# Opening pairs of six dense stages with eight products, input sums on GpSimd, gate loads issued by ScalarE

**Profile.** The page is one execution under the profiler, slowest core; times in us unless marked ns, Lnnn a source line. Parts: engine busy times, 40 slices in busy tenths (PEclk is TensorE's granted clock), DMA queues, the critical chain, the costliest instruction groups (busy, mean ns, idle before and its releaser), DMA issues. The chain is left out here.

```text
span 3636.9 us, 78894 instructions
## 1 busy us (share of the span) xinstructions
PE 3377.4 (93%) x31522; PEld 3180.7 (87%) x31522; DVE 2433.3 (67%) x4186; ACT 1493.2 (41%) x2808; POOL 426.9 (12%) x576
## 2 busy tenths in 40 slices
PE   5999999888899979999999999998898998999999
PEld 5999998768877879999999998987697886999998
DVE  7949687644654557959787697865454554589593
ACT  5535444342233334535454354433413333355353
POOL 0101003300122200101000010051002221001010
PEclk9999999999999989999999999999999999999999
DMA  2323233373111153323223333334821112523232
GB/s 79 92 86 95 79 115 117 111 273 126 54 40 38 33 156 95 91 82 97 85 84 92 89 92 104 94 111 154 282 82 40 44 42 65 154 79 94 87 90 83
DMA packets 530515, 354.82 MB, mean 98 GB/s; under 512 B 38242, under 2 KB 479500, under 8 KB 529394
## 3 DMA queue, kind: packets, MB, share of 16 engines
q1 hardware_dynamic: 509088, 342.87, 30.9%
q10 hardware_dynamic: 21074, 7.06, 0.8%
HBM read 321.34 MB, written 28.51 MB: 96 GB/s over the span
## 5 line engine op out<-in xcount | busy, mean ns | idle before, releaser
L235 ACT ACTIVATE slot_hi<-block 128x512 fp32r<-128x512 f32 (+1 forms) x540 | 334.1, 619 | 542.5 <-PE dense L513 251.4
L246 DVE TENSOR_TENSOR slot_lo<-block,slot_hi 128x512 fp32r<-128x512 f32 (+1 forms) x540 | 362.6, 674 | 223.7 <-ACT slot_hi L235 222.1
L511 PE MATMUL dense<-ffn_a_hi,slot_hi 128*128 128x288 f32 x1408 | 417.6, 297 | 11.4 <-DVE slot_lo L246 11.4
L512 PE MATMUL dense<-ffn_a_lo,slot_hi 128*128 128x288 f32 x1408 | 415.4, 295 | 0.0
L513 PE MATMUL dense<-ffn_a_hi,slot_lo 128*128 128x288 f32 x1408 | 414.0, 294 | 0.0
L235 ACT ACTIVATE slot_hi<-sum 128x512 fp32r<-128x512 f32 x336 | 212.4, 632 | 270.3 <-PE dense L364 176.4
L511 PEld LDWEIGHTS dense<-ffn_a_hi,slot_hi 128*128 128x128 f32 x1408 | 263.8, 187 | 13.6 <-DVE slot_lo L246 13.6
L362 PE MATMUL extra<-h_hi,slot_hi 128*128 128x288 f32 x896 | 265.9, 297 | 8.6 <-DVE slot_lo L246 7.5
L362 PE MATMUL dense<-s_hi,slot_hi 128*128 128x288 f32 x896 | 270.1, 301 | 1.4 <-DVE proj L434 0.5
L362 PE MATMUL extra<-s_hi,slot_hi 128*128 128x288 f32 x896 | 267.3, 298 | 0.0
L363 PE MATMUL extra<-s_lo,slot_hi 128*128 128x288 f32 x896 | 265.6, 296 | 0.0
(11 more groups left out here) (438 smaller groups left out, 9294.4 us busy)
## 6 DMA issues: line engine op xcount, KB each, us to landing
block<-in_ffn_w_gate_dram SPq DMA_DIRECT2D x176, 256.0 KB, 3.2
raw<-in_w_in_dram SPq DMA_DIRECT2D x76, 512.0 KB, 3.9
page<-in_cache_v_dram SPq DMA_DIRECT2D x128, 256.0 KB, 5.6
block<-in_ffn_w_down_dram SPq DMA_DIRECT2D x96, 256.0 KB, 2.8
page<-in_cache_k_dram SPq DMA_DIRECT2D x96, 256.0 KB
block<-in_ffn_w_up_dram SPq DMA_DIRECT2D x88, 256.0 KB, 3.0
block<-in_w_in_dram SPq DMA_DIRECT2D x72, 256.0 KB, 3.1
merge_gate<-gates_scratch SPq DMA_DIRECT2D x16, 864.0 KB, 5.0
```

The lines of the kernel that those rows point to most:

```text
L235: self.A.did(act.activation(out, tile, ACT.Copy), f"hi{key}")
L246: self.V.did(dve.tensor_tensor(lo, tile, hi.bitcast(F32), ALU.subtract), f"lo{key}")
L511: pe.matmul(o, w_hi[:, c - lo, :], self.a_hi[:, c, t], start=(c == 0), stop=False)
L512: pe.matmul(o, w_hi[:, c - lo, :], self.a_lo[:, c, t], start=False, stop=False)
```

**Old kernel.**

| | before |
|---|---|
| time, median of 3 runs | 3641.24 us (3636.63 to 3644.92) |
| the profiled execution | 3638.7 us, span 3636.9 us |
| granted TensorE clock, mean | 0.981 of full speed |
| busy: PE / DVE / ACT / POOL | 3377.4 / 2433.3 / 1493.2 / 426.9 us |
| from the start of one 288-column matmul to the next, no wait between | 0.13 us |
| the statistics in the opening of the last feed-forward: matmuls, root, first reciprocal start at | 3230.8, 3232.36, 3233.32 us |
| 128x512 sum or low part of a weight block, VectorE | 0.69 us |

**Computes.**

```python
def swiglu(h, w_gate, w_up, w_down):
    return (jax.nn.silu(h @ w_gate) * (h @ w_up)) @ w_down

for l in range(2):
    x = x + 0.5 * swiglu(rms_norm(x, ffn1_norm[l]), ffn1_w_gate[l], ffn1_w_up[l], ffn1_w_down[l])
    h = rms_norm(x, mix_norm[l])
    proj = h @ w_in[l]
    ...                                   # y_a: short convolution, y_b: RWKV-7, y_c: differential attention
    g_a, g_b, g_c = jnp.split(jax.nn.sigmoid(gates), 3, axis=-1)
    merged = g_a * (y_a @ w_branch_a[l]) + g_b * (y_b @ w_branch_b[l]) + g_c * (y_c @ w_branch_c[l])
    x = x + merged @ w_out[l]
    x = x + 0.5 * swiglu(rms_norm(x, ffn2_norm[l]), ffn2_w_gate[l], ffn2_w_up[l], ffn2_w_down[l])
y = rms_norm(x, final_norm)
```

**Modification.** The first pair of each of the six stages is computed without the seven-product scheme, as four blocks against all 576 tokens (96 matmuls in place of 84), in the order B11, B12, statistics, B21, B22; its results are evicted whole, and the second pair takes the place of an opening pair. The sums S1 to S4 are made by GpSimd from scaled copies that ScalarE writes (`part`), into the place of their own low parts; ScalarE and VectorE then split them. Setup makes no sums; the first feed-forward has them made in its opening. At the end of a stage the low part, the squares and the split of the sums stand at different blocks of the next chunk, not in one piece. In the merge the gate rows are loaded by ScalarE's queue: the first three at the start, each later one after the chunk three before it is rounded. The diff, cut to its core:

```diff
+        if plain:
+            w.freed[0], w.freed[1], w.freed[2], w.freed[j22] = (f"lo{n}_{p}" for n in ("B11", "B12", "B21", "B22"))
+        else:
+            w.freed[0], w.freed[1], w.freed[2], w.freed[j22] = f"t1_{p}", f"loT1_{p}", f"t4_{p}", f"loB22_{p}"
...
+    def plain_blocks(self, p):
+
+        for name in ("B11", "B12", "B21", "B22"):
+            self.block(p, name)
...
+    def plain_pair(self, pe, p, given):
+
+
+        core, V, tag = self.core, self.V, self.tag
+        E, D = core.E[1], core.D[0]
+        banks = ((E, "B11", 0), (D, "B12", 0), (E, "B21", 4), (D, "B22", 4))
+        for n, (out, name, c0) in enumerate(banks):
+            if name == "B12" and self.before is not None:
+                pe.wait_ge(V.sem, V.at(self.before))
+            if name == "B21":
+                core.stat_pe(pe, tag, V, self.Q)
+            pe.wait_ge(V.sem, V.at(f"lo{name}_{p}"))
+            w_hi, w_lo = self.weights.pieces(f"{name}_{p}")
+            for c in range(4):
+                if not given:
+                    pe.wait_ge(V.sem, V.at(f"{tag}lo{c0 + c}"))
+                for half in range(2):
+                    t, o = slice(half * NH, half * NH + NH), out[:, half, 0:NH]
+                    pe.matmul(o, w_hi[:, c, :], core.h_hi[:, c0 + c, t], start=(c0 + c == 0), stop=False)
+                    pe.matmul(o, w_hi[:, c, :], core.h_lo[:, c0 + c, t], start=False, stop=False)
+                    mm = pe.matmul(o, w_lo[:, c, :], core.h_hi[:, c0 + c, t], start=False, stop=(c0 + c == KD - 1))
+            self.Q.did(mm, f"used{name}_{p}")
...
+        second = p == self.first + 1
+        pe.wait_ge(V.sem, V.at(f"g2_{p - 1 if second else p - 2}"))
...
+    def plain_act(self, act, carried, tables):
+
+
+        core, tag, ahead = self.core, self.tag, lambda: self.weights.high(act)
+        if not carried:
+            ahead()
+            vec = self.own_vec
+            for q in range(4):
+                core.part(act, q, self.A, tag, vec)
+                core.part(act, q + 4, self.A, tag, vec)
+        ahead()
+        core.stat_act(act, tag, self.A, self.Q)
+        if tables is not None:
+            act.preload_act_table_set(tables)
+        ahead()
+        for q in range(3 if carried else 0, 4):
+            if q == 2:
+                ahead()
+            core.sums_hi(act, q, self.A, self.G, tag)
+        if carried:
+            ahead()
+
+    def plain_dve(self, dve, carried, gate, up, scaled):
+
+
+        core, V, tag, p = self.core, self.V, self.tag, self.first
+        ahead = lambda: self.weights.low(dve)
+        two = lambda t: t.rearrange("p (b t) -> p b t", b=2)
+        if not carried:
+            ahead()
+        ahead()
+        core.stat_dve(dve, tag, self.next_tag, self.A, V, self.Q, 0)
+        core.stat_dve(dve, tag, None, self.A, V, self.Q, 1)
+        ahead()
+        self.open_pair(dve, p + 1)
+        dve.wait_ge(self.Q.sem, self.Q.at(f"usedB21_{p}"))
+        dve.wait_ge(V.sem, V.at(f"{tag}rstd1"))
+        V.did(dve.tensor_tensor(two(gate), core.E[1][:, :, 0:NH], two(core.rstd[:]), ALU.mult), f"g2_{p}")
+        for q in range(3 if carried else 0, 4):
+            if q == 2:
+                ahead()
+            core.sums_lo(dve, q, self.A, V, tag)
+        if carried:
+            ahead()
+        dve.wait_ge(self.Q.sem, self.Q.at(f"usedB22_{p}"))
+        if scaled:
+            V.did(dve.tensor_tensor(two(up), core.D[0][:, :, 0:NH], two(core.rstd[:]), ALU.mult), f"c12_{p}")
...
+                    self.plain_pair(pe, p0, self.tag == "given")
+                else:
+                    self.turn(pe, p0 + q, f"ev{self.tag}0_{KD - 1}" if q == 0 else f"c12_{p0}" if (h, q) == (0, 1) else "pair")
...
+                        self.end_act(act, j - 1)
+                    if h == 1 and b == 2 and j >= 3 and j % 2 and not self.last:
+                        core.sums_hi(act, j // 2 - 1, self.A, self.G, self.next_tag)
+        ahead()
+        self.end_act(act, KD - 1)
+
+    def end_act(self, act, j):
+        core, c = self.core, ORDER[j]
+        act.wait_ge(self.V.sem, self.V.at(f"ev{self.tag}1_{j}"))
+        core.tail_act(act, j, c, self.A, self.V, self.next_tag, self.next_vec, self.last)
+        if not self.last:
+            core.part(act, c, self.A, self.next_tag, self.next_vec)
...
+                    if h == 1 and j and b == 1 and not self.last:
+                        core.tail_low(dve, ORDER[j - 1], self.A, V, self.next_tag, self.next_vec)
+                    if h == 1 and j and b == 2:
+                        core.tail_acc(dve, j - 1, self.A, V, self.next_tag)
+                        if j >= 3 and j % 2 and not self.last:
+                            core.sums_lo(dve, j // 2 - 1, self.A, V, self.next_tag)
...
+        self.add_down(dve, 1, KD - 1)
+        if not self.last:
+            core.tail_low(dve, ORDER[KD - 1], self.A, V, self.next_tag, self.next_vec)
+        ahead()
+        core.tail_acc(dve, KD - 1, self.A, V, self.next_tag)
...
-        gate_rows = core.gates_d.rearrange("p (b c) t -> p b c t", b=3)
-
-        def gates_for(c):
-            if c >= 3:
-                sp.wait_ge(V.sem, V.at(f"acc{c - 3}"))
-            sp.dma_start(self.gates[c % 3][:], gate_rows[:, :, c, :]).then_inc(core.gates_in[c % 3], 16)
         for n in range(self.branches):
             self.weights.send(sp, self.sends[n])
-            if n == 1:
-                for c in range(3):
-                    gates_for(c)
-            elif n % 3 == 2 and 5 <= n < self.branches - 4:
-                gates_for((n + 4) // 3)
...
+                if c + 3 < KD:
+                    self.gates_for(act, c + 3)
...
+    def gates_for(self, act, c):
+        core = self.core
+        rows = core.gates_d.rearrange("p (b c) t -> p b c t", b=3)
+        act.dma_start(self.gates[c % 3][:], rows[:, :, c, :]).then_inc(core.gates_in[c % 3], 16)
 
     def scalar_first(self, act):
+        for c in range(3):
+            self.gates_for(act, c)
...
+    def part(self, act, c, A, tag, vec):
+
+        q = c % 4
+        A.did(act.activation(self.s_raw[:, c // 4::2, q, :], self.x[:, c, :].rearrange("p (b t) -> p b t", b=2),
+                             ACT.Copy, scale=vec[:, c:c + 1]), f"{tag}part{c}")
+
+    def sums(self, pool, q, A, G, tag):
+
+        s = lambda i: self.s_raw[:, i, q, :]
+        pool.wait_ge(A.sem, A.at(f"{tag}part{q + 4}"))
+        G.did(pool.tensor_tensor(s(3), s(2), s(3), ALU.add), f"{tag}s1{q}")
+        pool.wait_ge(G.sem, G.at(f"{tag}s1{q}"))
+        G.did(pool.tensor_tensor(s(2), s(0), s(2), ALU.subtract), f"{tag}s3{q}")
+        pool.wait_ge(G.sem, G.at(f"{tag}s3{q}"))
+        G.did(pool.tensor_tensor(s(0), s(0), s(3), ALU.subtract), f"{tag}s2{q}")
+        pool.wait_ge(G.sem, G.at(f"{tag}s2{q}"))
+        G.did(pool.tensor_tensor(s(1), s(1), s(0), ALU.add), f"{tag}s4{q}")
+
+    def sums_hi(self, act, q, A, G, tag):
+        act.wait_ge(G.sem, G.at(f"{tag}s4{q}"))
+        A.did(act.activation(self.s_hi[:, :, q, :], self.s_raw[:, :, q, :], ACT.Copy), f"{tag}shi{q}")
+
+    def sums_lo(self, dve, q, A, V, tag):
+        dve.wait_ge(A.sem, A.at(f"{tag}shi{q}"))
+        V.did(dve.tensor_tensor(self.s_lo[:, :, q, :], self.s_raw[:, :, q, :], self.s_hi[:, :, q, :].bitcast(F32), ALU.subtract), f"{tag}slo{q}")
+
+    def tail_act(self, act, j, c, A, V, tag, vec, plain=False):
 
         one = lambda t: t[:, c, :]
-        q = c - 4
         scale = vec[:, c:c + 1]
         if plain:
             act.activation(one(self.xw), one(self.x), ACT.Copy, scale=scale)
         else:
             A.did(act.activation(one(self.h_hi), one(self.x), ACT.Copy, scale=scale), f"{tag}hi{c}")
-            if q >= 0:
-                if q:
-                    act.wait_ge(V.sem, V.at(f"{tag}s{q - 1}"))
-                A.did(act.activation(self.s_part[:], self.x[:, c, NH:NT], ACT.Copy, scale=scale), f"{tag}part{q}")
-        if between is not None:
-            between()
         act.wait_ge(V.sem, V.at(f"{tag}acc{j - 1}" if j else f"{tag}zero"))
         A.did(act.activation(self.sq[:], one(self.x), ACT.Square), f"{tag}sq{j}")
-        if q >= 0 and not plain:
-            act.wait_ge(V.sem, V.at(f"{tag}s{q}"))
-            act.activation(self.s_hi[:, 0:3, q, :], self.s_sum[:, 0:3, :], ACT.Copy)
-            A.did(act.activation(self.s_hi[:, 3, q, :], self.s_sum[:, 3, :], ACT.Copy, scale=vec[:, q:q + 1]), f"{tag}shi{q}")
-
...
-                    self.tail_dve(dve, c, c, A, V, "h", first_norm)
+                    self.tail_low(dve, c, A, V, "h", first_norm)
+                    self.tail_acc(dve, c, A, V, "h")
```

More of the change, by code:

```diff
@@ L259, in __init__, with pair @@
         self.at = {}
-    def pair(self, p, parity, left, right):
+    def pair(self, p, parity, left, right, plain=False):
         w, raw = self.weights, self.core.raw_block
@@ L278, in block @@
             w.block(key, core.raw_block[0][:], 0, n11)
+        elif name == "B12":
+            w.block(key, core.raw_block[1][:], 1, n12)
```

(182 more changed lines are left out.)

98 lines of the change are left out of this document (33 added, 65 removed).

**Effect.** New time over old: 0.9844, so faster.

The changed kernel takes 3583.58 us (median of four) against 3638.93 us before. One of the four executions took 9644.1 us, with nothing on record that tells why; it is left out of the ratio, and the median of the other three is 3582.29 us. The ratio is 0.9844, with a 95% interval of 0.9824 to 0.9863: 1.56% faster, where 0.45% was forecast. The profiled execution took 3581.48 us with a span of 3579.7 us, 57.2 us less than before; the mean granted TensorE clock is 0.981 in both.

The account below looks back on a forecast made before the run. TensorE was taken to bound the dense stages. Setup -14, merge -11, carried openings +6, first stage +7 and down products -4 sum to -16 us, giving 3625 us, range 3606 to 3641.

Parts of the forecast that it names:

- The case that it made against itself: Setup held by its loads (-5), opening-pair evictions 4 us later still in all six stages (+24): time ends near 3649 us.
- Merge: In the merge, gates on ScalarE's own queue end waits for late branch loads and gating: 11 us off.
- The merge's opening stays: At the merge's start, no change expected, since the first gates were already asked for first.
- Openings of the five carried stages: About 22 us of waits go, but added matmuls and later evictions leave each near 1 us worse, 6 us in all.
- Twelve more matmuls in each: In each of six stage openings, twelve added matmuls at 0.13 us cost 1.6 us.
- The new wait: In stage openings, VectorE's work before evictions takes 9.8 us against 6.9 of products, second bank about 1 more: 4 us each.
- Down products: In the down products, spread chunk ends take 4 us off the waits.
- Setup: In setup, taking input sums out of four chunks brings its end some 14 us forward, if no load holds it up.
- The first stage: In the first stage's opening, all four chunks of low parts stand before the eviction: about 7 us worse.

**Why the prediction was wrong.**

The direction was right, the size was not: 16 us were forecast, 55 measured. **The main cause of the measured gain is the order of requests in SyncE's load queue in the two merges.** With the gate loads moved to ScalarE's queue and nothing else changed, the kernel before fell from 3637.59 to 3614.57 us; with them put back into the changed kernel it rose from 3583.58 to 3609.38 us. That is some 24 of the 55 us. The rest comes from input sums that left VectorE, in setup and in the down products, and from the openings. Three steps of the prediction failed: the merge was priced at less than half, the five carried openings were given the wrong sign, and the down products were priced at a third. The case that it made against itself was also mis-added: with 5 us from setup in place of 14 and 24 us more in the openings, its terms come to 3658 us and not to 3649.

- **Merge, forecast 11 us off, measured 24.** The mechanism was right: a gate load that waits for a merged chunk stands ahead of weight blocks that need not wait, 53.4 us of waiting in one merge, and the blocks come late. The term was under-sized because it counted only TensorE's waits of one name (13.4 us of gating that followed late blocks). 6.7 us more stood in the list under the first gated product of each merge (line below), and fell to 1.9. The other 10 us of the two merges stood in no wait. Most of them, 8.5 us, are matmuls that started 0.24 us apart in place of 0.13 while the granted clock was 0.50 of full, 1.2 GHz, in and after the waits of 3.0 to 3.5 us; those stretches went with the waits. "The merge's opening stays" was wrong by 4.5 us the other way, as ScalarE needs 2.04 us to ask for three loads before its first work.

```profile
PE dense L845 <- DVE merge_acc L929: 6.7, 2, 3.5
```

- **The queue.** The Trainium skill (DMA: Bandwidth & Descriptors, Issuing engines are not separate DMA queues) says that starting DMAs from several engines saves only the sequencer's time to issue them, as all run on the same 16 DMA engines. The trace agrees that no rate was gained: 137 GB/s in the last merge before and 149 after are nearly the same bytes, in less time. It does not agree with "only": what was saved here is a wait that stood in one queue ahead of loads that had nothing to do with it, not issue time.
- **Openings of the five carried stages, forecast 6 us worse, measured 8.8 us better.** This step had the wrong sign. Twelve more matmuls in each, 8.0 us in all, were right. The new wait, for the eviction that VectorE does behind the statistics and two reciprocals, is there but is 11.0 us in all and not 20. For the first bank it is 1.5 us in the projections and 2.0 to 2.1 us in the feed-forwards, where 2.9 had been counted; for the second it is 0.7 us in the projections and 0.1 to 0.3 us in the feed-forwards, where about 1 had been. From that it follows that 27.8 us left the openings (8.8 + 8.0 + 11.0), where 22 had been read from the list of waits. The listed waits of these openings add up to 23.8 us. Beside them, the 0.16 us that a wait costs over its listed length fell by 2.5 us in all, and the matmuls of the statistics took 2.2 us less; the clock had no part, as steps slowed without a wait lost 9.5 us before and 10.0 after. No run did the eight products alone, so this share rests on the traces.

The last opening after the change, on VectorE and then on TensorE (timeline; start us, us, instruction, idle before):

```profile
3174.41 1.95 DVE L1390 RECIPROCAL norm_rstd<-norm_rstd 128x288 f32<-128x288 f32 x1 [0.90 <-ACT norm_rstd L1384]
...
3176.89 1.89 DVE L1390 RECIPROCAL norm_rstd<-norm_rstd 128x288 f32<-128x288 f32 x1
...
3181.16 0.75 DVE L481 TENSOR_TENSOR ffn21t_gate<-extra,norm_rstd 128x576 f32<-128x576 f32 x1
```

```profile
3172.37 1.22 PE L1377 MATMUL extra<-norm_acc,ones 128*128 128x288 f32 x4
...
3181.97 0.40 PE L375 MATMUL extra<-h_hi,slot_hi 128*128 128x288 f32 x1 [2.00 <-DVE ffn21t_gate L481]
...
3184.50 0.61 PE L375 MATMUL dense<-h_hi,slot_hi 128*128 128x288 f32 x1 [0.34 <-DVE ffn21t_up L492]
```

From the statistics to the freed bank it is 9.6 us (3172.37 to 3181.97), and 9.8 had been counted; TensorE's own work in between took 7.6 us (9.6 less the wait of 2.0), not the 6.9 us that were set against it.

- **Down products, forecast 4 us off, measured 13.8.** All 11.4 us of waits for a low part that the three feed-forwards had (first line below) fell away, and some 2 us with them; the forecast took a third of the list without a reason in the rows. It also put this down to the spread of the chunk ends. With the ends in one piece again, and the sums left on GpSimd, the kernel took 3584.32 us and the down products stayed without a gap, so it is the sums that mattered (the sums on VectorE with the ends spread were not run). Four of them, 0.45 to 0.52 us each, stood in every second chunk end on VectorE, with a wait for ScalarE behind them (two of these instructions below, kernel before).

```profile
PE dense L511 <- DVE slot_lo L246: 11.4, 9, 1.3
```

```profile
394.52 0.51 DVE L1260 SCALAR_TENSOR_TENSOR s_sum<-x,vec_all,s_sum 128x288 f32<-128x288 f32 x1
...
397.00 1.06 DVE L1271 TENSOR_TENSOR s_lo<-s_sum,s_hi 128x864 fp32r<-128x864 f32 x1 [0.75 <-ACT s_hi L1241]
```

- **Setup (14 us forecast, 15.4 measured)** was right, mechanism and size. **The first stage (7 us forecast, 9.1 measured)** was right in sign and near in size: part of the sums that left setup came back as four splits on VectorE. They stand ahead of the eviction of the second bank, which TensorE waits 3.1 us for; the first bank is evicted ahead of them, and TensorE waits 2.8 us for it. Some 2.8 us more, which the forecast did not have, are matmuls that started 0.24 us apart while the granted clock was 0.50 of full, 1.2 GHz, from 53.2 to 63.5 us, around these waits.
- **Mixing** between the dense stages ran the same instructions and still differed by -8.4 and +3.2 us. In the six profiled executions of this study its first run took 680.4 to 688.8 us, its second 678.3 to 682.0. Of the 57.2 us between the two spans some 5 are of this kind, and no run tells what makes them.

**What to carry to other kernels.**

Read a load queue as a program in order: a request that waits for a result holds every load behind it, so give requests with late conditions a queue of their own, and ask for the first of them where the issuing engine has time. A list of waits under-counts what a stall costs, as with the 10 us of the two merges here; where the clock of the stretch is below full, price the whole stretch against the step of an undisturbed run. When work moves off an engine and is rescheduled in the same change, test the two apart: in the down products here the move was all and the new schedule nothing.

**What the runs showed of the hardware.**

VectorE slowed while GpSimd made the input sums. In the last merge of the changed kernel (timelines of POOL and DVE):

```profile
3159.20 1.14 POOL L1337 TENSOR_TENSOR s_raw<-s_raw 128x288 f32<-128x288 f32 x1
3160.42 1.20 POOL L1339 TENSOR_TENSOR s_raw<-s_raw 128x288 f32<-128x288 f32 x1
```

```profile
3152.89 0.75 DVE L1371 TENSOR_TENSOR norm_acc<-norm_acc,norm_sq 128x576 f32<-128x576 f32 x1
...
3159.60 1.36 DVE L1371 TENSOR_TENSOR norm_acc<-norm_acc,norm_sq 128x576 f32<-128x576 f32 x1
3160.88 1.29 DVE L246 TENSOR_TENSOR slot_lo<-block,slot_hi 128x512 fp32r<-128x512 f32 x1
```

The same sum of squares took 0.75 us with GpSimd idle and 1.36 us beside one of its sums, a low part 1.29 in place of 0.69; GpSimd's own sum took 0.81 us alone and up to 1.21. The reciprocal, with one input, took 1.89 us beside GpSimd's sums (second one of the first stage) and 1.89 us after they had ended (second one of the last opening). The Trainium skill (SBUF — State Buffer, Who interferes with whom) says that a VectorE instruction with two SBUF inputs contends with a GpSimd instruction that reads SBUF, and one with at most one such input, outside VectorE's two-port modes, does not; the trace agrees with both. In the merge and the down products it cost TensorE next to nothing (0.7 us of waits in the last merge). In the first feed-forward's opening one sum of weight blocks took 1.29 us beside GpSimd's last input sum and not 0.68, ahead of the eviction that TensorE waits 2.8 us for.

Three load requests together hold ScalarE for 2.04 us; a later one alone takes 0.53 us.
